# A hybrid decoder layer on one core: twelve expert dots and the resolving of one-hot picks move from VectorE to GpSimd

**Trace summary.** One profiled execution on the slowest core, in us unless ns is written; L12 is line 12 of the kernel. 1 busy time (PEld: TensorE's weight loads), 2 busy tenths in 40 slices (PEclk: granted clock), 3 DMA queues, 4 the chain that ended last, 5 costly groups with the idle time before them and its releaser, 6 DMA issues.

```text
span 2048.9 us, 28553 instructions
## 1 busy us (share of the span) xinstructions
PE 1811.1 (88%) x11068; PEld 1612.3 (79%) x11068; DVE 1533.7 (75%) x2026; ACT 901.0 (44%) x1449; POOL 532.5 (26%) x426
## 2 busy tenths in 40 slices
PE   6999999999999999956775344699999999999997
PEld 6999999999999887856775233578878888888886
DVE  4464444444465548999999999877888889999997
ACT  5444444444433442122232999733333344343433
POOL 0000000001044003433333577112121224444431
PEclk9999999999999999978888556799999999999999
DMA  9566555655466879999999999599999999999994
GB/s 312 164 170 171 165 166 171 175 170 166 146 178 229 301 260 419 381 421 386 389 386 380 391 386 384 190 342 352 387 398 368 406 365 391 395 402 408 396 405 186
DMA packets 293543, 627.88 MB, mean 306 GB/s; under 512 B 10364, under 2 KB 223405, under 8 KB 234958
## 3 DMA queue, kind: packets, MB, share of 16 engines
q0 software_dynamic: 48400, 343.95, 42.2%
q1 hardware_dynamic: 244558, 282.20, 40.5%
q10 hardware_dynamic: 496, 0.58, 0.1%
HBM read 622.45 MB, written 8.44 MB: 308 GB/s over the span
## 4 chain that ended last, share of the span: by engine, by line
PE 66%; DVE 19%; DVEq 6%; issue 4%; DMA 2%; POOL 2%; ACT 1%; SPq 0%; POOLq 0%; ACTq 0%
PE ps L1950 33%; PE ps L1611 23%; DVE u_ring L1436 9%; DVEq L1391 6%; PE ps L1792 4%; PE ps L1778 1%; PE ps L1717 1%; DMA v_raw<-in_peer_v 1%; DVE pick L1424 1%; DMA u_ring<-in_peer_u,idx_all 1%; PE ps L1698 1%; DVE ones_d L1472 1%; DVE ones_d L1466 1%; PE ps L1707 1%; DVE key_all L1427 1%
## 5 line engine op out<-in xcount | busy, mean ns | idle before, releaser
L1200 DVE TENSOR_TENSOR w_lo<-raw,w_hi 128x2048 fp32r<-128x2048 f32 x112 | 259.1, 2313 | 323.6 <-ACT w_hi L730 323.6
L1611 PE MATMUL ps<-act_hi,w_hi 128*128 128x256 f32 x1536 | 442.1, 288 | 4.6 <-DVE act_lo L1324 2.9
L1611 PE MATMUL ps<-act_lo,w_hi 128*128 128x256 f32 x1536 | 435.9, 284 | 0.0
L1611 PE MATMUL ps<-act_hi,w_lo 128*128 128x256 f32 x1536 | 435.8, 284 | 0.0
L1135 ACT ACTIVATE v_hi<-v_raw 128x2048 fp32r<-128x2048 f32 x128 | 245.5, 1918 | 407.9 <-PE ps L1950 205.4
L1950 PE MATMUL ps<-v_hi,c_hi 128*128 128x512 f32 x1024 | 404.3, 395 | 3.0 <-DVE c_lo L1509 2.9
L1950 PE MATMUL ps<-v_hi,c_lo 128*128 128x512 f32 x1024 | 403.5, 394 | 0.0
L1950 PE MATMUL ps<-v_lo,c_hi 128*128 128x512 f32 x1024 | 402.1, 393 | 0.0
L1436 DVE CUSTOM_DVE_ANT_0 u_ring<-u_ring,ps 128x2048 f32<-128x2048 f32 x156 | 353.0, 2277 | 11.1 <-DMA u_ring<-in_peer_u,idx_all 11.0
L1505 DVE TENSOR_TENSOR v_lo<-v_raw,v_hi 128x2048 fp32r<-128x2048 f32 x128 | 293.1, 2290 | 71.0 <-ACT v_hi L1135 70.8
L730 ACT ACTIVATE w_hi<-raw 128x2048 fp32r<-128x2048 f32 x112 | 214.1, 1911 | 262.2 <-PE ps L1611 217.4
(11 more groups left out here) (241 smaller groups left out, 2158.4 us busy)
## 6 DMA issues: line engine op xcount, KB each, us to landing
v_raw<-in_peer_v SPq DMA_DIRECT2D x128, 1024.0 KB, 7.3
raw<-in_w_in SPq DMA_DIRECT2D x80, 1024.0 KB
raw<-in_w_out SPq DMA_DIRECT2D x16, 1024.0 KB
wq<-in_peer_w_q SPq DMA_DIRECT2D x8, 2048.0 KB, 13.6
raw<-in_w_br_a SPq DMA_DIRECT2D x16, 512.0 KB
bias_by_query<-bias_by_distance POOLq DMA_DIRECT2D x1, 4096.0 KB, 20.6
bias_st<-bias_by_query POOLq DMA_DIRECT2D x16, 256.0 KB, 4.7
raw<-in_w_br_b SPq DMA_DIRECT2D x16, 256.0 KB
```

The lines of the kernel that those rows point to most:

```text
L1200: nc.vector.tensor_tensor(w_lo[:, j % NHL], raw[:, j % NRAW], w_hi[:, j % NHL].bitcast(F32), ALU.subtract).then_inc(lo_done, 1)
L1611: last = nc.tensor.matmul(out_ap, w_parts[wp][:, slot, k], act_parts[ap][:, k], start=(k == k0 and m == 0), stop=(k == k1 - 1 and m == 2))
```

**Starting point.**

| | before |
|---|---|
| time, median of 3 runs (us) | 2048.87 (2048.87 to 2052.45) |
| the profiled execution's own time / its span (us) | 2050.19 / 2048.9 |
| TensorE (matmul) busy | 1811.1 us, 88% |
| VectorE busy | 1533.7 us, 75% |
| ScalarE busy | 901.0 us, 44% |
| GpSimd busy | 532.5 us, 26% |
| mean granted TensorE clock | 0.935 |

**Reference program.**

```python
def peer_ffn(h, w_q, sub_keys, u_tab, v_tab):
    n = B * T
    xt = h.reshape(n, D)
    q = (xt @ w_q).reshape(n, PEER_HEADS, 2, PEER_QDIM // 2)
    s = jnp.einsum("nhpd,hpkd->nhpk", q, sub_keys).astype(jnp.float32)
    s1, i1 = lax.top_k(s[:, :, 0], PEER_TOPK)
    s2, i2 = lax.top_k(s[:, :, 1], PEER_TOPK)
    cand_s = (s1[..., :, None] + s2[..., None, :]).reshape(n, PEER_HEADS, PEER_TOPK * PEER_TOPK)
    cand_i = (i1[..., :, None] * PEER_KEYS + i2[..., None, :]).reshape(n, PEER_HEADS, PEER_TOPK * PEER_TOPK)
    top_s, pos = lax.top_k(cand_s, PEER_TOPK)
    experts = jnp.take_along_axis(cand_i, pos, axis=-1)
    g = jax.nn.softmax(top_s, axis=-1).astype(h.dtype)
...
        a = jax.nn.gelu(jnp.einsum("td,thkd->thk", xc, u_tab[ec]))
        return jnp.einsum("thk,thkd->td", gc * a, v_tab[ec])
```

**Modification.** Twelve dots of units 2 to 7 go from VectorE to GpSimd. Each is four products of 128x512 in two halves; VectorE frees each half by a semaphore (`beside`) just ahead of one of its own dots, and ScalarE sums the product up. ScalarE now also scales the first tile's `xg`. For units 1 to 15 the pick steps 10 and 11 (product of the one-hot comparison with the key indices, and the sum over 16) go to GpSimd as a product and four halving additions; VectorE gets a conversion of `ti` to float32 in step 8 instead. The pick steps are dealt out anew (units 0 to 7 now carry 155 steps of the 165 that VectorE keeps between dots; before, 171 of 195), the 11 one-hot groups of VectorE start in unit 9, and the slots of the ring are handed on in a new order.

```diff
--- before
+++ after
...
 PICK_STEPS = 13
+COMPARED = 9
 PICKS = PH * PTOP
...
                                              + [(10, k) for k in (0, 3, 5, 8, 11, 13)] + [(11, 1)])}
-DVE_GROUP_AT = {at: n for n, at in enumerate([(10, k) for k in (0, 1, 5, 6, 10, 11, 15)] + [(11, k) for k in (1, 5, 6, 10)])}
+DVE_GROUP_AT = {at: n for n, at in enumerate([(9, k) for k in (1, 5, 9, 14)] + [(10, k) for k in (1, 5, 9, 14)] + [(11, k) for k in (1, 5, 9)])}
 ACT_GROUPS, DVE_GROUPS = len(ACT_GROUP_AT), len(DVE_GROUP_AT)
...
 EARLY = [(u, k) for u in range(N_EARLY) for k in range(PTOP)]
-STEPS_BY_UNIT = {0: 13, 1: 16, 2: 20, 7: 18, 8: 8, 9: 16, 10: 0, 11: 0}
+STEPS_BY_UNIT = {0: 17, 1: 14, 2: 14, 3: 22, 4: 22, 5: 22, 6: 22, 7: 22, 8: 10, 9: 0, 10: 0, 11: 0}
...
-    return u >= PH and k in (2, 7, 12) and (u, k) not in ((8, 2), (11, 12))
+    if u < PH:
+        return 3 <= u < PH - 1 and k in (4, 11) or u == PH - 1 and k in (6, 11) or u == 2 and k in (5, 11)
+    return k in (2, 7, 12) and (u, k) not in ((8, 2), (11, 12))
...
-def quiet(u, k):
-    return on_pool(u, k) or on_pool(u, k - 1) or on_pool(u, k - 2)
+def next_dots(n):
+    return [m for m in range(n + 1, min(n + 6, len(EARLY))) if not on_pool(*EARLY[m]) and not on_pe(*EARLY[m])][:2]
...
+HALVES = [(n, half) for n in range(len(EARLY)) if on_pool(*EARLY[n]) for half in range(2)]
+HALF_AT = [next_dots(n)[half] for n, half in HALVES]
+assert HALF_AT == sorted(set(HALF_AT))
+FREE_AT = [n + (6 if on_pool(*EARLY[n]) else 3.5 if on_pe(*EARLY[n]) else 0) for n in range(len(EARLY))]
 def slot_order():
-    freed = sorted(range(len(EARLY)), key=lambda n: n + (4.5 if on_pool(*EARLY[n]) else 3.5 if on_pe(*EARLY[n]) else 0))
+    freed = sorted(range(len(EARLY)), key=lambda n: FREE_AT[n])
     slots = []
...
-    plan, done = {}, PICK_STEPS
+    order = []
+    for u in range(1, NU):
+        first = 1 if u == 2 else 2
+        order += [(u, step) for step in range(first)]
+        if u > 1:
+            order.append((u - 1, PICK_STEPS - 1))
+        order += [(u, step) for step in range(first, COMPARED + 1)]
+    order.append((NU - 1, PICK_STEPS - 1))
+    plan, done, due = {}, 0, 0
     for u in range(N_EARLY):
-        open_at = [k for k in range(PTOP) if (3 <= k < 10 if u == 0 else not quiet(u, k) and not on_pe(u, k)) and (u != 7 or k < 11) and (u != 8 or k > 9)]
-        count = STEPS_BY_UNIT.get(u, 26)
+        open_at = [k for k in range(PTOP) if (u > 0 or k > 2) and not on_pe(u, k) and not on_pool(u, k)]
+        count = STEPS_BY_UNIT[u]
         for n, k in enumerate(open_at):
-            upto = done + (n + 1) * count // len(open_at) - n * count // len(open_at)
-            plan[u, k] = [divmod(m, PICK_STEPS) for m in range(done, upto)]
-            done = upto
+            upto = due + (n + 1) * count // len(open_at)
+            plan[u, k] = []
+            while done < upto and not (plan[u, k] and plan[u, k][-1][1] == COMPARED):
+                plan[u, k].append(order[done])
+                done += 1
+        due += count
+    assert done == len(order)
     return plan
...
 PICK_PLAN = pick_plan()
-assert sum(len(steps) for steps in PICK_PLAN.values()) == (NU - 1) * PICK_STEPS
+COMPARED_AT = {u: PTOP * c + k for (c, k), steps in PICK_PLAN.items() for u, step in steps if step == COMPARED}
+assert all(at < PTOP * (u - 1) + 7 for u, at in COMPARED_AT.items() if u < N_EARLY and u > 1)
+POOL_WORK = sorted([(at, True, n, half) for (n, half), at in zip(HALVES, HALF_AT)] + [(at + 0.5, False, u, 0) for u, at in COMPARED_AT.items()])
...
     rows_t = at("rows_t", 32, [P, 2, NK, P])
-    diag_st = at("diag_st", 48, [P, P])
+    diag_st = at("diag_st", 49, [P, 2, P])
     ident_r = at("ident_r", 48.5, [P, P])
...
     ti = at("ti", 202.1875, [P, 2, PTOP], U32)
+    ti_f = at("ti_f", 202.6875, [P, 2, PTOP])
     ts = at("ts", 202.4375, [P, PTOP])
...
     prod_ok = sem("prod_ok")
+    beside = sem("beside")
+    cmp_ok = sem("cmp_ok")
+    res_ok = sem("res_ok")
+    pk_pool = sem("pk_pool")
     rt_pe = sem("rt_pe")
...
-        def products(n):
-            pool.wait_ge(u_in[SLOT[n]], u_count(n))
-            for c in range(NWIDE):
-                if c % 2 == 0:
-                    pool.wait_ge(dot_ok, dve_dots(*EARLY[n + 1 + c // 2]))
+        def products(n, half):
+            if half == 0:
+                pool.wait_ge(u_in[SLOT[n]], u_count(n))
+            pool.wait_ge(beside, HALVES.index((n, half)) + 1)
+            for c in range(2 * half, 2 * half + 2):
                 cols = u_ring[:, SLOT[n], WIDE * c:WIDE * c + WIDE]
-                last = nc.gpsimd.tensor_tensor(cols, cols, xg[:, 1, WIDE * c:WIDE * c + WIDE], ALU.mult)
-            last.then_inc(prod_ok, 1)
+                last = nc.gpsimd.tensor_tensor(cols, cols, xg[:, EARLY[n][0] // PH, WIDE * c:WIDE * c + WIDE], ALU.mult)
+            if half:
+                last.then_inc(prod_ok, 1)
+        def resolve(u):
+            pool.wait_ge(cmp_ok, u)
+            nc.gpsimd.tensor_tensor(pick[:, :, :, :], pick[:, :, :, :], ti_f[:, :, :].unsqueeze(2).to_broadcast([P, 2, PTOP, PTOP]), ALU.mult).then_inc(pk_pool, 1)
+            for n, width in enumerate((8, 4, 2)):
+                pool.wait_ge(pk_pool, 4 * (u - 1) + n + 1)
+                nc.gpsimd.tensor_tensor(pick[:, :, :, 0:width], pick[:, :, :, 0:width], pick[:, :, :, width:2 * width], ALU.add).then_inc(pk_pool, 1)
+            pool.wait_ge(pk_pool, 4 * u)
+            nc.gpsimd.tensor_tensor(key_all[:, :, PTOP * u:PTOP * u + PTOP].unsqueeze(3), pick[:, :, :, 0:1], pick[:, :, :, 1:2], ALU.add).then_inc(res_ok, 1)
+        work_done = 0
         for n, (u, k) in enumerate(EARLY):
-            if k == 0:
-                pool.wait_ge(idx_ok, u + 1)
             if n == 0:
...
                 pool.wait_ge(sk_pe, 4)
+            freed = FREED[n - RING_U] if n >= N_FEW + RING else min(n, N_FEW) - RING
+            while work_done < len(POOL_WORK) and POOL_WORK[work_done][0] <= (FREE_AT[freed] if freed >= 0 else freed):
+                _, halved, m, half = POOL_WORK[work_done]
+                if halved:
+                    if (m, half) == HALVES[0]:
+                        pool.wait_ge(xn2_ok, 2)
+                    products(m, half)
+                else:
+                    resolve(m)
+                work_done += 1
+            if k == 0:
+                pool.wait_ge(idx_ok, u + 1)
             if N_FEW <= n < N_FEW + RING:
...
                 wait(pool, dot_ok, n - RING + 1)
-            elif on_pool(*EARLY[FREED[n - RING_U]]):
-                pool.wait_ge(sum_dot, pool_dots(*EARLY[FREED[n - RING_U]]))
-            elif on_pe(*EARLY[FREED[n - RING_U]]):
-                pool.wait_ge(rt_pe, 4 * pe_dots(*EARLY[FREED[n - RING_U]]))
+            elif on_pool(*EARLY[freed]):
+                pool.wait_ge(sum_dot, pool_dots(*EARLY[freed]))
+            elif on_pe(*EARLY[freed]):
+                pool.wait_ge(rt_pe, 4 * pe_dots(*EARLY[freed]))
             else:
-                if on_pool(*EARLY[FREED[n - RING_U] - 1]):
-                    products(FREED[n - RING_U] - 1)
-                pool.wait_ge(dot_ok, dve_dots(*EARLY[FREED[n - RING_U]]))
+                pool.wait_ge(dot_ok, dve_dots(*EARLY[freed]))
             gather(u_ring[:, SLOT[n]], u_tab, u, k).then_inc(u_in[SLOT[n]], 16)
-        for n in FREED[-RING_U:]:
-            if on_pool(*EARLY[n - 1]):
-                products(n - 1)
+        for _, halved, m, half in POOL_WORK[work_done:]:
+            products(m, half)
         pool.wait_ge(prod_ok, pool_dots(N_EARLY, 0))
...
                 squared(0)
+            if w == 9:
+                nc.scalar.activation(xg[:, 0], xg[:, 0], ACT.Copy, scale=stat[:, 3, 6:7]).then_inc(xn2_ok, 1)
             if w == 10:
...
             if k == 0:
-                if on_pool(c - 1, 12):
-                    sum_of(c - 1, 12)
+                for pk in (11, 12):
+                    if on_pool(c - 1, pk):
+                        sum_of(c - 1, pk)
                 if c == PH:
...
                         scores_of(u + 1)
-            if (c, k) == (10, 0):
+            if (c, k) == (9, 0):
                 late_keys_turned()
...
                 rows_turned(c, k - 2)
-            if k in (6, 11) and on_pool(c, k - 4):
-                sum_of(c, k - 4)
+            if c >= PH and k in (6, 11) and on_pool(c, k - 4) or c < PH and k > 4 and k != PTOP and on_pool(c, k - 5):
+                sum_of(c, k - 4 if c >= PH else k - 5)
             if (c, k) in ACT_GROUP_AT:
...
                 nc.vector.tensor_scalar(thl[:, 1], tp[:, :], PTOP - 1, None, ALU.bitwise_and)
+                if u:
+                    nc.vector.tensor_copy(ti_f[:, :, :], ti[:, :, :])
             elif step == 9:
-                nc.vector.tensor_tensor(pick[:, :, :, :], thl[:, :, :].unsqueeze(3).to_broadcast([P, 2, PTOP, PTOP]), iota_pick,
-                                        ALU.is_equal)
```

(11 more changed lines are left out.)

**Estimate beforehand.** VectorE was taken to bound the early dots: 46 us less work minus 12 us of collisions offers 34 us, of which transfers and ScalarE let through 20 to 24. Forecast 2027 us, 1.1% faster, range 2010 to 2045.

**Outcome.** Run time stayed within half a per cent, down by 0.44%.

| | before | after |
|---|---|---|
| time, median of 5 runs (us) | 2048.87 (2047.31 to 2052.45) | 2041.22 (2036.29 to 2045.10) |
| ratio after / before, 95% interval | | 0.9956 (0.9940 to 0.9972) |
| the profiled execution's own time / its span (us) | 2050.19 / 2048.9 | 2045.10 / 2043.8 |

The account below looks back on a forecast made before the run.

Parts of the forecast that it names:

- VectorE bound the first tile: Early dots, 850 to 1300 us: VectorE sets the pace, busy 47 to 49 of every 50 us, waiting 0.1 us for rows.
- 46 us less work for VectorE, 34 us with the collisions taken off: VectorE sheds 28 us of dots and 21 us of pick steps, gains 3 us of conversions; 12 us of collisions leave 34.
- Collisions with GpSimd for 12 us: GpSimd's 24 halves and 15 resolves hold up VectorE instructions that read SBUF alone, perhaps 0.3 us each, 12 us.
- 20 us from a quicker pace of gathers in the first tile: First tile: gathers go from 2.66 to 2.5 us, 0.16 x 128, giving 20 us and hardly more, near the transfer limit.
- About 4 us in the second tile, held by ScalarE: Second tile: ScalarE is busy 49.6 of 50 us, so shorter VectorE work there gives only about 4 us.
- The way to the slower side: GpSimd's in-order queue: waiting products and resolves hold gathers, 2.5 us at each of 27, 68 us, about 2071 us; slower 0.10.

**Why the prediction was right in direction and wrong in size.**

**The main cause.** The kernel gained 0.44% (0.28 to 0.60%) and not 1.1%, because the twelve dots that went from VectorE to GpSimd brought nothing that can be measured. With those dots back on VectorE and only the resolving of the picks (product and sum over the one-hot comparison) on GpSimd, the kernel took 2042.53 us, ratio 0.9962 to the kernel before, against 0.9956 for the whole change. The time from VectorE's indices of unit 0 to its coefficients of unit 7, the last thing it computes of a unit (the first-tile stretch; a unit is one head of one tile of tokens, 16 dots), was 366.9 against 366.7 us. The twelve dots take 27 us of VectorE in that stretch, and nearly all of it came back in three shapes: its waits for GpSimd's resolved picks rose by 6 us (12.5 against 6.4), its instructions other than dots took 9 us more over the shortest of their form ("stretched" by 12.1 against 3.2 us), and its waits for rows rose from 0 to 10.9 us. The first two come from the 60 us that GpSimd spends on the products: with the products cut to 32 of 512 columns, and everything else in place, they fell to 5.2 and 4.0 us, the stretch to 355.1 us and the kernel to 2031.04 us, ratio 0.9909. The third comes from transfers, and stands behind the others: half the bytes of each gather alone made the stretch 3.7 us shorter, the cut products alone 11.6 us, both 22.7 us (stretch 344.0 us, kernel 2018.99 us).

**VectorE bound the first tile: right.** Before the change it was busy 47 to 49 of every 50 us from 850 to 1150 us and waited for no rows there; halving the gathered bytes in the kernel before left the time at ratio 0.9996 (0.9987 to 1.0006). That ruled out a transfer limit before the change, although the DMA engines showed as 98 to 101% busy.

**46 us less work for VectorE, 34 us with the collisions taken off: close.** Its busy time, which holds the stretched instructions, fell by 36.4 us. In the first-tile stretch the dots gave 27.1 us where 28 were put. The pick steps of the first tile fell from 96.1 to 85.0 us when only the resolving was moved; with the products beside them they took 93.8 us. So the work went as forecast. What came of it did not: the first-tile stretch became 4.6 us shorter, because VectorE stood idle more.

**Collisions with GpSimd for 12 us: the term that was mis-sized.** It counted only the 0.3 us or so by which each half product, freed beside a dot, and each resolve outlast it, and put VectorE's waits for GpSimd's resolved picks at nothing. GpSimd is one queue: a product stands behind gathers that wait for a slot (one waited 3.62 us for TensorE) and then runs beside VectorE's pick steps, not beside the dot. A conversion of 32 numbers per partition took 3.18 us next to a product, against 0.17 us at best. The resolves wait in the same queue behind products and gathers, and VectorE stands until they are done. The price of GpSimd in the first tile was 12.1 us of stretched instructions (2.8 before the change) and 12.5 us of waits, about 25 us, twice the estimate. The waits can turn into stretched time: when VectorE's index step was moved later, the 12.5 us of waits vanished, the stretched time rose from 12.1 to 24.1 us, and the kernel became slower (ratio 0.9983 against 0.9956). The Trainium skill ("SBUF — State Buffer", section "Who interferes with whom") says that VectorE and GpSimd share a pair of ports that one of them holds for a whole instruction. The traces agree: stretched were casts, tensor-scalar, tensor-tensor and scalar-tensor-tensor instructions on SBUF (a comparison of 692 ns took 1220 ns on average with the index step late; the coefficients of unit 6, 0.15 us in the other units of the tile, took 2.05 us, until 1106.60 us, where a half product of GpSimd had ended at 1106.56), while the dots, which read one operand from PSUM, kept 2276 to 2279 ns and the maxima of 256 numbers 428 ns.

**20 us from a quicker pace of gathers in the first tile: the wrong step that carried the sum.** It gave 4.6 us. From the coefficients of unit 2 to those of unit 5 a unit went from 43.9 to 41.0 us, 2.74 to 2.56 us a gather, a gain per gather as large as the 0.16 us forecast. That 2.56 us lies at the 2.55 us which the prediction took for the limit of the transfers is luck: with half the bytes a gather still took 2.49 to 2.53 us, because VectorE's waits for GpSimd rose to 22.3 us. (The 2.5 us that the prediction counted with lay below its own limit.) And the gain was multiplied by 128 gathers. Unit 0 had nothing taken from it and its part got 2.8 us longer, with more pick steps dealt to it; at the end of the tile, five dots between the coefficients of units 6 and 7, where the kernel before does no pick steps, the time rose by 6.6 us with the steps dealt there. So 4.6 us were left of 20. Dealing those steps elsewhere did not help (368.3 us against 366.7), but VectorE then waited once 5.3 us for TensorE's matrix and 2.5 us for ScalarE, so what the steps cost there is not shown.

**About 4 us in the second tile, held by ScalarE: right in size, its cause read from the trace and not tested.** It gave 2.5 us. Between the coefficients of units 7 and 11 the kernels with the new dealing took 163.8 to 164.1 us, whether rows came twice as fast or the first tile's products were cut, and 166.3 us with the index step late. ScalarE was busy 49.7 of 50 us from 1200 to 1250 us, but VectorE was busy 48.7 of 50 us there as well, and no run took work from ScalarE. What the first tile gains arrives at the end in full: with the cut products and half the bytes together the first-tile stretch was 22.7 us shorter than after the change, and the kernel's time 22 us.

**The way to the slower side** was that GpSimd's queue would hold the gathers for 68 us. Nothing of that size came: the rows that VectorE waited for cost 10.9 us. Nor was it the holding that made this wait, as with the products cut, and GpSimd free sooner, it was 14.2 us, and with half the bytes and whole products it was 0.

**What to carry to other kernels.**

Before moving work from VectorE to GpSimd, count the time that GpSimd will compute and ask which VectorE instructions run beside it. Here those with an operand in PSUM kept their time, short casts, comparisons and sums on SBUF waited until GpSimd's instruction ended, and 60 us of products, with the transfers close behind, ate the 27 us that twelve dots could give. Ask also what VectorE will wait for from GpSimd's queue. A DMA share near 1 was no sign of a limit in the kernel before; halving the bytes showed it at once. When a saved amount per step is multiplied up, count only the steps where the bottleneck's work really fell.

**What the runs showed of the hardware that was not expected.**

- GpSimd's products of 128x512 took 1276 ns on average, and those of 128x32 still 259 ns, so the four of a cut product still take 1 us together.
- With the index step late, VectorE's waits for GpSimd went from 12.5 us to 0, its stretched time rose from 12.1 to 24.1 us, and the kernel's ratio to the kernel before rose by 0.0027: in these two kernels the price of sharing with GpSimd only changed its name in the trace, from an idle wait to a longer instruction. It is not a fixed sum; with half the bytes the two came to 31.3 us.
- In the kernel before, the DMA engines show 0.98 busy at 377 GB/s (1000 to 1050 us), and with the dots back on VectorE 1.01 at 426 GB/s (900 to 950 us). With half the bytes in the kernel before they still show 0.65 at 198 GB/s (1000 to 1050 us).
